# Hybrid decoder layer on eight cores: how normalised tokens are turned, where gate rows come from, and the order of ScalarE's and VectorE's work

## The chip, the cores and the metric

The kernel runs on the 8 cores of one Trainium2 chip. Each core takes 2 of the 16 sequences, and all cores read the same weights; there is no traffic between cores. The metric is the device time of the slowest core in microseconds. A core has a matrix engine (TensorE, PE in the rows), a vector engine (VectorE, DVE), an activation engine (ScalarE, ACT), GpSimd (POOL) and SyncE (SP), which here only issues transfers; each works through its own instructions in order and waits on semaphores for the others. "PEld" in the rows is TensorE's weight load, which lies beside its matmuls.

## The reference

One decoder layer: a half-step SwiGLU, then a mix of windowed attention and gated linear attention (GLA), then a second half-step SwiGLU. Each part is fed by a normed, modulated copy of the residual `h`, and its output is scaled by a gate vector of the sequence:

```python
mod = silu(c) @ w_mod + b_mod            # (B, 9*1024): shift, scale, gate for each part
u = modulate(rms_norm(h, g_ffn1), sh1, sc1)
h = h + 0.5 * (1 + gt1) * swiglu(u, ffn1_w1, ffn1_w3, ffn1_w2)
u = modulate(rms_norm(h, g_mix), sh2, sc2)
h = h + (1 + gt2) * token_mixing(u, w_in, ...)     # attention, GLA, merge, w_out
u = modulate(rms_norm(h, g_ffn2), sh3, sc3)
h = h + 0.5 * (1 + gt3) * swiglu(u, ffn2_w1, ffn2_w3, ffn2_w2)
```

`rms_norm` is over the 1024 channels of a token; `modulate(h, shift, scale)` is `h * (1 + scale) + shift` by channel. Inside `token_mixing`, GLA's decay comes from a low-rank pair: `u @ w_down` (1024 to 16), then `@ gla_gate_up` (16 to 512).

## The kernel before

**Data.** `h` is held in SBUF with tokens on partitions (16 tiles of 128 tokens by 1024 channels, `f32`). All products read `u`, the normed copy in `bf16` with channels on partitions: `u[:, dc, token]`, 8 channel chunks by 2048 tokens. Four groups of 512 tokens (`ts`, or `g` in a norm) are the unit of the products: 8 matmuls of 128x128 weights on 512 tokens make one PSUM bank. Weights come as `f32` in 1 MB transfers (0.5 MB in attention) into two staging buffers `stg`, and GpSimd casts them to `bf16` into slots; the cast waits for the last matmul on the slot's old weight, and the load after next waits for the cast.

**A norm** (`l` = 0, 1, 2 for FFN 1, mixing, FFN 2; 16 tiles per sequence). For each tile `tt`, ScalarE squares and sums `h` (`nsq`, into one of four buffers `tmp4` to `tmp7`, called `xs`), and after four tiles takes the reciprocal root (`nrr`). VectorE multiplies the four tiles by it (`nmul`, 128x1024 to `bf16`, in `xs` again). TensorE turns each tile with 8 transposes of 128x128 (`turn`, line 960), 32 for a group, into all four banks of one half of PSUM. ScalarE and VectorE then write two chunk pairs of `u` each (`uset`), which is where scale and shift are applied.

**Gate rows.** The factor `0.5 * (1 + gate)` is folded into `w2` and `w_out` when GpSimd casts them (lines 1637 and 1644), and for that it must lie as a row of 1024 numbers on every partition (`gsh`, two buffers). `modG` leaves it with channels on partitions. For each `(l, b)`, VectorE builds a diagonal (`diag`), TensorE multiplies an all-ones `f32` matrix with it (`rows`, 4 matmuls for each half row), and VectorE copies it out of PSUM (`rowc`).

**Low-rank product** (`gd`): four jobs, one for each token group, 8 matmuls with a weight of 16 columns on 512 tokens each. Their outputs stand at PSUM partitions 0, 32, 64 and 0.

**Order.** Function `lay_out` lists all jobs with planned durations, a lag per engine and ring buffers; `Planner.run` simulates them and so fixes each engine's order once, at build time. Dense products stand in a stream of which TensorE may take any of the next 10; all other jobs go by earliest planned start. What is written out is in that order on each engine, SyncE's transfers among them, with semaphore waits in between. A planned duration that is wrong delays nothing by itself, but an engine that reaches a job whose input is late stands, and so does everything behind it. The modulation products of `w_mod` (`mod`, 36 tiles of 256 columns) are spread over the first FFN of sequence 0, three after each pair of hidden tiles and three after each token group of the last round.

Of the kernel before, what the change touches and what calls it, by code (L numbers as in the profile page):

```python
# [12 lines left out]
P = 128  # L13
S = 2048
D = 1024
DC = 8
# [18 lines left out]
FIRST = (4, 5, 6, 7, 0, 1, 2, 3)  # L35
FINAL = [False]
# [108 lines left out]
class Planner:  # L145
# [24 lines left out]
    def run(self):  # L170
# [55 lines left out]
        while done < total:  # L226
            best = None
            for e in self.LAG:
# [11 lines left out]
                for j, c in cand:  # L240
                    s = start_of(j)
                    if s is None:
                        continue
                    k = (s, c, j.ready if c < 5 else 0.0, j.n)
                    if first is None or k < first[0]:
                        first = (k, j)
                if first and (best is None or first[0][0] < best[0][0]):
# [4 lines left out]
            s, j = best[0][0], best[1]  # L252
# [22 lines left out]
            for f in follow.get(j.name, ()):  # L275
                f.left -= 1
                f.ready = max(f.ready, up if f.eng != j.eng or j.name[0] == "y" else j.end + (0.0 if j.eng in ("PE", "SP") else 0.13))
# [5 lines left out]
def lay_out():  # L283
# [10 lines left out]
                   rs=tmp[4:6], sg=tmp[6:8], th=tmp[0:2], m2=tmp[2:4], dg=tmp[0:2])  # L294
# [15 lines left out]
    def ask(w, us=3.7, cast=1.86, ring="wmix", after=()):  # L310
# [17 lines left out]
    def norm(l, b, tt, after):  # L328
        g = tt // 4
        J("ACT", ("nsq", l, b, tt), 1.06, after, takes=[("xs", ("xs", l, b, tt))], cls=1)  # L330
        if tt % 4 == 3:
            J("ACT", ("nrr", l, b, g), 0.5, [("nsq", l, b, t) for t in range(tt - 3, tt + 1)], cls=1)
            for t in range(tt - 3, tt + 1):
                J("DVE", ("nmul", l, b, t), 0.85, [("nrr", l, b, g)], cls=1)
                J("PE", ("turn", l, b, t), 0.46, [("nmul", l, b, t), ("turn", l, b, t - 1) if t % 4 else None],
                  takes=[("hi", ("turn", l, b, g, i)) for i in range(4)] if t % 4 == 0 else [], frees=[("xs", l, b, t)])
            for i in range(4):
                J("DVE" if i % 2 else "ACT", ("uset", l, b, g, i), 0.9 if i % 2 else 1.35, [("turn", l, b, tt), ("modA", l), ("modset", 12 * l + i)],
                  frees=[("turn", l, b, g, i)], cls=1)

    def mod(t):
# [4 lines left out]
        if t % 12 == 11:  # L346
            J("DVE", ("modG", t // 12), 0.17, [("modset", t)])

    def rows(l, b):
# [6 lines left out]
        for hf in range(2):  # L356
            J("DVE", ("diag", l, b, hf), 0.6, [("modG", l)] + old, takes=[("dg", ("dg", l, b, hf))], cls=2)
            J("PE", ("rows", l, b, hf), 0.9, [("diag", l, b, hf)], takes=[("lo", ("rows", l, b, hf))], frees=[("dg", l, b, hf)])
            J("DVE", ("rowc", l, b, hf), 0.6, [("rows", l, b, hf)], frees=[("rows", l, b, hf)], cls=2)

    def ffn(l, b):
        first = l == 0 and b == 0
        back = []
        if first:
            back = list(range(12, 24))
# [1396 lines left out]
```

## Time and profile before

| | us |
|---|---|
| three runs | 3278.7, 3316.6, 3612.6 |
| median of the runs | 3316.6 |
| the profiled execution, device time | 3280.25 |
| its slowest core, first to last instruction | 3278.7 |
| its other cores | 3267.6 to 3277.1 |
| TensorE busy / not busy in the span | 3180.0 / 98.7 |
| VectorE, ScalarE, GpSimd busy | 1484.7, 1071.8, 874.1 |

The profile is that of the slowest core. A busy engine had at least one instruction under way; matmul records overlap, since the next starts some 0.2 us after the last while each is recorded as 0.38 us long. The idle time of an engine counts only where that engine is on the chain of work that ends last.

### The profile page before, as it was taken

The page shows a single profiled execution, that of the slowest core. Times are in us where ns is not written, and L with a number is a line of the kernel's source. Part 1 is how long each engine was busy: PE and PEld are TensorE (multiplying, and loading weights), DVE is VectorE, ACT ScalarE, POOL GpSimd, SP SyncE. Part 2 cuts the span into 40 slices and gives each one's busy share as a digit, 9 for nine tenths or more (in the row PEclk, how much of TensorE's full clock was granted, in tenths as well). Part 3 has the DMA queues.
Part 4 walks back from the last instruction along what each step waited for, and adds up shares of the span by engine and source line. Part 5 has one row for each costly group of instructions (what it writes and reads, how often), then busy time and mean ns, then how long its engine had stood idle before and what let it go on. Part 6 is the DMA issues. An engine that isn't in the chain of part 4 may idle for free.

```text
span 3278.7 us, 52467 instructions; the slowest of 8 cores (3267.6 to 3278.7 us)
## 1 busy us (share of the span) xinstructions
PE 3180.0 (97%) x18529; PEld 1600.2 (49%) x18529; DVE 1484.7 (45%) x2258; ACT 1071.8 (33%) x1812; POOL 874.1 (27%) x798
## 2 busy tenths in 40 slices
PE   4999999999999999999999999999999999999999
PEld 2444444556654444444444444455566444444444
DVE  3333344677653452343343334447776444433233
ACT  4210034676642331110341110457766232301101
POOL 1333241113524361231230241010154244402310
PEclk9999999999999999999999999999999999999999
DMA  9544341212115451231550250021211335502511
GB/s 269 161 142 137 121 154 52 59 47 78 53 58 161 142 180 65 78 121 46 180 205 2 78 167 26 1 59 46 79 53 56 106 126 175 170 4 74 167 39 78
DMA packets 286628, 329.06 MB, mean 100 GB/s; under 512 B 8322, under 2 KB 258680, under 8 KB 286376
## 3 DMA queue, kind: packets, MB, share of 16 engines
q1 hardware_dynamic: 285664, 325.21, 31.5%
q8 instruction: 158, 2.59, 0.3%
q14 instruction: 94, 0.77, 0.1%
q10 hardware_dynamic: 712, 0.49, 0.1%
HBM read 308.90 MB, written 16.78 MB: 99 GB/s over the span
## 4 chain that ended last, share of the span: by engine, by line
PE 87%; DMA 4%; DVE 2%; ACT 2%; issue 2%; POOL 1%; SPq 1%; DVEq 0%; ACTq 0%; POOLq 0%
PE ps L894 86%; DMA stg<-ffn_w 2%; ACT tmp L1151 1%; PE ps L960 1%; SPq L1687 1%; DMA h<-x 1%; POOL arena L1637 1%; DMA stg<-w_mod 1%; DVE arena L1336 1%; DVE tmp L1336 1%; POOL arena L1650 1%; DVE arena L1328 0%; DMA y<-h 0%; ACT half L1151 0%; DVE tmp L1332 0%
## 5 line engine op out<-in xcount | busy, mean ns | idle before, releaser
L894 PE MATMUL ps<-u,wb 128*128 128x512 bf16 x4608 | 1062.1, 379 | 14.5 <-DVE arena L1336 8.2
L894 PE MATMUL ps<-u,arena 128*128 128x512 bf16 x3904 | 867.3, 380 | 12.9 <-POOL arena L1650 10.2
L1151 ACT ACTIVATE half<-ps 128x512 bf16<-128x512 f32 x512 | 301.3, 595 | 1473.8 <-PE ps L894 1468.6
L894 PE MATMUL ps<-arena 128*128 128x512 bf16 (+4 forms) x3688 | 724.5, 357 | 8.0 <-DVE tmp L1336 4.0
L894 PEld LDWEIGHTS ps<-u,wb 128*128 128x128 bf16 x4608 | 440.1, 98 | 550.1 <-issue 47.2
L1328 DVE TENSOR_TENSOR arena<-ps,half 128x512 bf16<-128x512 f32 x352 | 243.3, 691 | 898.6 <-PE ps L894 887.6
L894 PEld LDWEIGHTS ps<-u,arena 128*128 128x128 bf16 x3904 | 382.1, 98 | 474.3 <-issue 21.1
L1328 DVE TENSOR_TENSOR h<-ps,h 128x512 f32<-128x512 f32 x576 | 398.1, 691 | 315.8 <-PE ps L894 315.5
L1650 POOL CAST wb<-stg 128x1024 bf16<-128x1024 f32 (+2 forms) x282 | 290.6, 1059 | 934.3 <-PE ps L894 812.0
L894 PEld LDWEIGHTS ps<-arena 128*128 128x128 bf16 (+1 forms) x3688 | 334.1, 100 | 364.8 <-issue 21.0
L1637 POOL TENSOR_TENSOR arena<-stg,gsh 128x512 bf16<-128x512 f32 x176 | 220.3, 1288 | 834.5 <-PE ps L894 805.4
L1650 POOL CAST arena<-stg 128x1024 bf16<-128x1024 f32 x148 | 153.1, 1063 | 310.0 <-DMA stg<-ffn_w 199.4
L894 PE MATMUL ps<-wb,u 128*128 128x128 bf16 (+1 forms) x2560 | 213.7, 242 | 8.1 <-DVE arena L1336 6.3
L1151 ACT ACTIVATE tmp<-ps 128x512 f32<-128x512 f32 x192 | 114.3, 598 | 325.3 <-PE ps L894 321.1
L894 PEld LDWEIGHTS ps<-wb,u 128*128 128x128 bf16 x2560 | 190.0, 111 | 37.1 <-issue 20.3
L1666 POOL TENSOR_SCALAR arena<-arena,tiny 128x256 bf16<-128x256 f32 x120 | 123.0, 1034 | 163.6 <-DVE arena L1336 95.1
L1151 ACT ACTIVATE tmp<-h 128x1024 bf16<-128x1024 f32 x96 | 101.3, 1056 | 192.1 <-DVE h L1328 128.0
L894 PE MATMUL ps<-arena,wb 128*128 128x512 bf16 x640 | 159.0, 379 | 0.3 <-POOL wb L1650 0.3
L1151 ACT ACTIVATE tmp<-tmp 128x512 f32<-128x512 f32 x176 | 111.1, 632 | 16.4 <-ACT tmp L1151 0.4
L894 PE MATMUL ps<-wb,arena 128*128 128x512 bf16 x512 | 113.2, 379 | 0.0
L1336 DVE SCALAR_TENSOR_TENSOR tmp<-cst,ps 128x512 f32<-128x512 f32 (+1 forms) x160 | 97.5, 648 | 29.9 <-PE ps L894 29.7
L1328 DVE TENSOR_TENSOR arena<-ps,tmp 128x512 bf16<-128x512 f32 x128 | 84.5, 686 | 45.8 <-ACT tmp L1151 28.5
(83 smaller groups left out, 1801.1 us busy)
## 6 DMA issues: line engine op xcount, KB each, us to landing
stg<-ffn_w SPq DMA_DIRECT2D x132, 1024.0 KB, 6.1
stg<-w_in SPq DMA_DIRECT2D x48, 1024.0 KB, 5.3
stg<-w_mod SPq DMA_DIRECT2D x28, 1024.0 KB, 6.3
stg<-w_in SPq DMA_DIRECT2D x52, 512.0 KB, 3.8
h<-x SPq DMA_DIRECT2D x32, 512.0 KB, 7.5
stg<-w_branch_gla SPq DMA_DIRECT2D x16, 1024.0 KB, 7.7
stg<-w_out SPq DMA_DIRECT2D x16, 1024.0 KB, 5.4
y<-h SPq DMA_DIRECT2D x32, 512.0 KB, 2.9
```

Of the source, the lines that this page charges most:

```text
L894: return eng.matmul(out=out, lhsT=lhsT, rhs=rhs, start=start, stop=stop)
L960: r = eng.transpose(out=bank16("turn", l, b, g, dc // 2)[:, o0:o0 + P], in_=src[:, dc * P:(dc + 1) * P], identity=ident_bf[:])
L1151: return eng.activation(out=out, in_=in_, func=func, bias=bias, scale=scale, accum_out=accum_out)
L1328: return eng.tensor_tensor(out=out, in0=in0, in1=in1, op=op)
L1336: return eng.scalar_tensor_tensor(out=out, in0=in0, scalar=s, in1=in1, op0=op0, op1=op1)
L1637: r = eng.tensor_tensor(out=w2buf[:, 2 * i + a, cs], in0=st[:, a * D + hf * TS:a * D + hf * TS + TS], in1=row_buf(l, b)[:, cs], op=ALU.mult)
L1650: r = eng.tensor_copy(out=slot(w)[:, o:min(o + D, size)], in_=st[:, o:min(o + D, size)])
L1666: eng.tensor_scalar(out=Sbf[:, cc % 8, :], in0=T_[cc % 2], scalar1=ebl[:, s % 3, c4:c4 + 1], scalar2=None, op0=ALU.mult).then_inc(ev["S"]. ...
L1687: eng.dma_start(out=pstage[FIRST.index(t)], in_=view(w_mod, t * 256, 256)).then_inc(landed[f"a{t}"].add(), 16)
```

## The change

It has four parts.

1. Norms `l` = 1 and 2 (not 0) turn their tiles by a transposing transfer that SyncE issues (`tr`): one per tile, 128x1024 `bf16` from `xs` straight into `u`. `uset` then works on `u` in place. The buffer `xs` is free when the transfer has landed.
2. Gate rows: `Gmod[:, l]` (both sequences, 16 rows) is transposed once per `l` on TensorE (`gT`), copied to SBUF, written to a small DRAM tensor `grow` in which each row of 1024 is contiguous (`gout`), and read back with a broadcast over partitions into `gsh` (`rows`, now a transfer).
3. The `gd` jobs of token groups 0, 1 and 2 are one job, in which the matmuls of the three groups alternate for each weight chunk; group 3 stays apart.
4. The planner: a job may be given a head start when candidates are ranked (`EARLY`, and a ScalarE job of class 0 that needs another function table); casts, `uset` and SyncE's lag have other planned durations; `mod` goes two after each pair and four after each token group of the last round.

```diff
+GD = ((0, 1, 2), (3,))
-    LAG = dict(PE=0.27, ACT=0.21, DVE=0.21, POOL=0.22, SP=2.0)
+    LAG = dict(PE=0.27, ACT=0.21, DVE=0.21, POOL=0.22, SP=2.2)
+    EARLY = dict(tr=3.0, bias=0.6, qkn=0.6, T=0.6)
-                    k = (s, c, j.ready if c < 5 else 0.0, j.n)
+                    early = self.EARLY.get(j.name[0], 0.0)
+                    if e == "ACT" and c == 0 and self.SETS.get(j.name[0], table) != table:
+                        early = self.TABLE
+                    k = (s - early, c, j.ready if c < 5 else 0.0, j.n)
...
-                J("PE", ("turn", l, b, t), 0.46, [("nmul", l, b, t), ("turn", l, b, t - 1) if t % 4 else None],
-                  takes=[("hi", ("turn", l, b, g, i)) for i in range(4)] if t % 4 == 0 else [], frees=[("xs", l, b, t)])
+                if l:
+                    J("SP", ("tr", l, b, t), 1.3, [("nmul", l, b, t)], frees=[("xs", l, b, t)])
...
-        for hf in range(2):
-            J("DVE", ("diag", l, b, hf), 0.6, ...)
-            J("PE", ("rows", l, b, hf), 0.9, ...)
-            J("DVE", ("rowc", l, b, hf), 0.6, ...)
+        J("SP", ("rows", l, b), 1.9, [("gout", l)] + old)
...
-                        for _ in range(3):
+                        for _ in range(2):
                             t = back.pop(0)
                             ask(("wmod", t), ring="wffn")
...
-                        for t in range(24 + 3 * ts, 27 + 3 * ts):
+                        for t in back[4 * ts:4 * ts + 4]:
...
+    grow = nc.dram_tensor("grow", [3, DC, NB, P], F32, kind="Internal").ap()
...
+                    eng.transpose(out=bank(*job)[0:DC * NB, 0:P], in_=Gmod[:, l, :, :].rearrange("p n b -> p (n b)"),
+                                  identity=ident32[:])
...
                     for kc in range(DC):
-                        r = mm(bank(*job)[pb:pb + 16, :], wv[:, kc, :], u[:, kc, ts * TS:(ts + 1) * TS], kc == 0, kc == DC - 1)
+                        for ts in GD[g]:
+                            pb = 32 * (ts % 3)
+                            r = mm(bank(*job)[pb:pb + 16, :], wv[:, kc, :], u[:, kc, ts * TS:(ts + 1) * TS], kc == 0, kc == DC - 1)
...
                 elif kind == "uset":
-                    q.wait_ge(*ev["ps"]("turn", l, b, 4 * g + 3))
+                    if l:
+                        for tt in range(4 * g, 4 * g + 4):
+                            q.wait_ge(*turned(l, b, tt))
...
+                elif kind == "tr":
+                    q.wait_ge(*ev["nmul"](l, b, tt))
+                    eng.dma_start_transpose(out=u[:, :, tt * P:(tt + 1) * P], in_=t32("xs", l, b, tt)[:].bitcast(BF16))
```

How this moves instructions. TensorE at the start of attention in sequence 0, before (`u,wb` are products of `u` with a q or k weight, `bd_bf` the sum of squares of a head, `L960` the transposes of token group 3 of the mixing norm):

```order
L894 MATMUL ps<-u,wb2 128x512 x8
L894 MATMUL ps<-half5,bd_bf 128x512
L894 MATMUL ps<-u,wb3 128x512 x8
L894 MATMUL ps<-half4,bd_bf 128x512
L960 MATMUL ps<-ident_bf,tmp4 128x128 x8
L960 MATMUL ps<-ident_bf,tmp5 128x128 x8
L894 MATMUL ps<-u,wb3 128x512 x8
L894 MATMUL ps<-half5,bd_bf 128x512
L960 MATMUL ps<-ident_bf,tmp6 128x128 x8
L960 MATMUL ps<-ident_bf,tmp7 128x128 x8
```

Of the change, the same place:

```order
L914 MATMUL ps<-u,wb1 128x512 x16
L914 MATMUL ps<-half4,bd_bf 128x512
L914 MATMUL ps<-u,wb1 128x512 x8
L914 MATMUL ps<-half4,bd_bf 128x512
L914 MATMUL ps<-u,wb3 128x512 x8
L914 MATMUL ps<-half5,bd_bf 128x512
L914 MATMUL ps<-u,wb3 128x512 x8
```

The transposes are gone. Nine q and k products now stand ahead of the first that reads token group 3; before there were eight.

SyncE's queue some 60 us earlier, in the last round of that FFN, before (the last `w_mod` loads and the first of attention; each waits for the cast of the load before the last):

```order
L1682 DMA stg1<-w_mod 128x8x256
L1682 DMA stg0<-w_mod 128x8x256
L1682 DMA stg1<-w_in 128x8x128
L1682 DMA stg0<-w_in 128x8x128
L1682 DMA stg1<-w_in 128x8x128
```

Of the change (token groups 1 and 2 of the mixing norm; each `DMA_TRANSPOSE` waits for VectorE's product of its tile):

```order
L1728 DMA_TRANSPOSE u<-tmp4 128x8x128
L1728 DMA_TRANSPOSE u<-tmp5 128x8x128
L1728 DMA_TRANSPOSE u<-tmp6 128x8x128
L1728 DMA_TRANSPOSE u<-tmp7 128x8x128
L1701 DMA stg0<-w_mod 128x8x256
L1701 DMA stg1<-w_in 128x8x128
L1701 DMA stg0<-w_in 128x8x128
L1701 DMA stg1<-w_in 128x8x128
L1728 DMA_TRANSPOSE u<-tmp4 128x8x128
L1728 DMA_TRANSPOSE u<-tmp5 128x8x128
L1728 DMA_TRANSPOSE u<-tmp6 128x8x128
```

There are 16 such groups of four transfers in the program, among the same weight loads in the same order.

## Rows read from the trace of the kernel before

**Rows 1.** The page: busy time, share of the span and instructions of each engine.
```profile
PE 3180.0 (97%) x18529; PEld 1600.2 (49%) x18529; DVE 1484.7 (45%) x2258; ACT 1071.8 (33%) x1812; POOL 874.1 (27%) x798
```

**Rows 2.** Busy time by stretch: us; PE, PEld, DVE, ACT, POOL; granted clock, DMA share, GB/s.
```profile
0.00:80.00 80.00, 33.40 (x288) 19.09 (x289) 23.59 (x63) 36.49 (x53) 8.77 (x12) 1.00 0.90 268
...
560.00:640.00 80.00, 73.71 (x628) 43.26 (x629) 49.98 (x72) 55.31 (x99) 8.32 (x8) 1.00 0.16 43
...
1280.00:1360.00 80.00, 80.00 (x372) 36.15 (x370) 29.92 (x44) 6.57 (x11) 11.86 (x10) 1.00 0.08 27
```

**Rows 3.** Groups by line and shape: count, busy us, mean ns, idle before.
```profile
L1151 ACT ACT_TABLE_LOAD x47 | 60.3, 1283 | 26.7 <-DVE smallT L1355 18.3 <-PE ps L894 7.0
...
L960 PE MATMUL ps<-ident_bf,tmp 128*128 128x128 bf16 x768 | 53.6, 223 | 3.5 <-DVE tmp L1332 3.1
...
L894 PE MATMUL ps<-arena 64*128 64x256 bf16 x216 | 28.4, 328 | 3.0 <-DVE tmp L1336 2.7
...
L894 PE MATMUL ps<-u,wb 128*16 128x512 bf16 x64 | 15.1, 379 | 0.0
...
L894 PE MATMUL ps<-tmp,ones 128*128 128x128 f32 x96 | 12.4, 279 | 0.7 <-DVE tmp L1328 0.3 <-DVE h L1328 0.2 <-issue 0.2
...
L894 PEld LDWEIGHTS ps<-u,wb 128*16 128x16 bf16 x64 | 5.1, 89 | 7.8 <-issue 1.7
```

**Rows 4.** The chain that ended last, in time: start, us, what (one turned group).
```profile
455.36 1.79 PE ps L960 x32
```

**Rows 5.** Timeline as attention of sequence 0 begins: last group's `nmul`, `uset`, a product.
```profile
561.03 1.42 DVE L1332 TENSOR_SCALAR tmp<-h,tiny 128x1024 bf16<-128x1024 f32 x2 [0.21 <-ACT tiny L1151]
...
567.59 1.43 ACT L1151 ACTIVATE u<-ps,modT,Amod 128x512 bf16<-128x512 bf16 x2
...
571.20 1.44 ACT L1151 ACTIVATE u<-ps,modT,Amod 128x512 bf16<-128x512 bf16 x2
...
575.04 1.89 PE L894 MATMUL ps<-u,wb 128*128 128x512 bf16 x8 [1.12 <-DVE arena L1336]
```

**Rows 6.** DMA issues: names, count, KB each, median us from issue to landing.
```profile
stg<-w_in SPq DMA_DIRECT2D x48, 1024.0 KB, 5.3
...
stg<-w_in SPq DMA_DIRECT2D x52, 512.0 KB, 3.8
...
stg<-w_in SPq DMA_DIRECT2D x2, 64.0 KB, 2.2
```

**Rows 7.** The page: DMA queue, packets, MB, share of 16 engines over the span.
```profile
q1 hardware_dynamic: 285664, 325.21, 31.5%
```

**Rows 8.** Timeline between the halves of a merge: `nmul`, last `nsq`, first tanh.
```profile
1083.14 1.41 DVE L1332 TENSOR_SCALAR tmp<-h,tiny 128x1024 bf16<-128x1024 f32 x2
...
1093.73 1.06 ACT L1151 ACTIVATE tmp<-h 128x1024 bf16<-128x1024 f32 x1 [0.31 <-DVE h L1328]
...
1096.88 0.60 ACT L1151 ACTIVATE tmp<-ps 128x512 f32<-128x512 f32 x1
```

**Rows 9.** Timeline of TensorE: one score step and one low-rank job.
```profile
746.05 0.39 PE L894 MATMUL ps<-arena 64*128 64x256 bf16 x4
746.38 1.89 PE L894 MATMUL ps<-u,wb 128*16 128x512 bf16 x8
```

**Rows 10.** Timeline of TensorE, FFN 1 of sequence 0: a stall and who ended it.
```profile
312.00 18.21 PE L894 MATMUL ps<-u,arena 128*128 128x512 bf16 x70 [4.80 <-POOL arena L1650]
```

**Rows 11.** Busy time by stretch (columns as in rows 2), before and after that stall.
```profile
300.00:312.00 12.00, 7.20 (x77) 3.93 (x75) 2.08 (x10) 1.19 (x2) 6.07 (x6) 0.97 0.80 253
312.00:325.00 13.00, 13.00 (x47) 5.34 (x48) 1.38 (x2) 1.79 (x3) 6.07 (x6) 0.77 0.68 219
```

**Rows 12.** Timeline: first gate row's products, first cast of `w2`, its first use.
```profile
122.37 2.02 PE L894 MATMUL ps<-tmp,ones 128*128 128x128 f32 x16
...
125.34 9.82 POOL L1637 TENSOR_TENSOR arena<-stg,gsh 128x512 bf16<-128x512 f32 x8 [12.66 <-DVE gsh L1399]
...
150.13 41.60 PE L894 MATMUL ps<-arena 128*128 128x512 bf16 x192
```

More of the change, by code:

```diff
@@ L308, in lay_out, with ask @@
     asked = []
-    def ask(w, us=3.7, cast=1.86, ring="wmix", after=()):
+    def ask(w, us=3.7, cast=1.98, ring="wmix", after=()):
         if ("load", w) in pl.jobs:
@@ L637, in merge @@
                 for hf in range(2):
-                    ask(("wo", b, th, dh, hf), us=3.7, cast=4.49, after=[("rowc", 1, b, 0), ("rowc", 1, b, 1)])
+                    ask(("wo", b, th, dh, hf), us=3.7, cast=4.9, after=[("rows", 1, b)])
             for t8 in range(8):
@@ L927, in _ @@
                     r.then_inc(ev["ps"].add("mod", t), 1)
-                elif kind == "rows":
+                elif kind == "gT":
+                    l, = k
+                    q.wait_ge(*ev["modG"](l))
                     gone(q, *job)
-                    out = bank(*job)
-                    q.wait_ge(*ev["diag"](*k))
-                    for a in range(4):
-                        r = mm(out[:, a * P:(a + 1) * P], ones32[:], t32("dg", *k)[:, a * P:(a + 1) * P], True, True)
-                    r.then_inc(ev["ps"].add(*job), 1)
+                    eng.transpose(out=bank(*job)[0:DC * NB, 0:P], in_=Gmod[:, l, :, :].rearrange("p n b -> p (n b)"),
+                                  identity=ident32[:]).then_inc(ev["ps"].add(*job), 1)
                 elif kind in ("a", "b"):
@@ L1378, in _ @@
                     r.then_inc(ev["modA"].add(l), 1)
+                elif kind == "gTc":
+                    l, = k
+                    q.wait_ge(*ev["ps"]("gT", l))
+                    eng.tensor_copy(out=gTs[l], in_=bank("gT", l)[0:DC * NB, 0:P]).then_inc(ev["gTc"].add(l), 1)
                 elif kind == "modG":
@@ L1407, in _ @@
                     l, b, g, i = k
-                    q.wait_ge(*ev["ps"]("turn", l, b, 4 * g + 3))
+                    if l:
+                        for tt in range(4 * g, 4 * g + 4):
+                            q.wait_ge(*turned(l, b, tt))
+                    else:
+                        q.wait_ge(*ev["ps"]("turn", l, b, 4 * g + 3))
                     q.wait_ge(*ev["modA"](l))
@@ L1631, in _ @@
                         opened(w)
-                        for hf in range(2):
-                            q.wait_ge(*ev["rows"](l, b, hf))
+                        q.wait_ge(*landed["row"](l, b))
                         for a in range(2):
@@ L1640, in _ @@
                         b, th, dh, hf = w[1:]
-                        for i in range(2):
-                            q.wait_ge(*ev["rows"](1, b, i))
+                        q.wait_ge(*landed["row"](1, b))
                         for a in range(4):
```

124 lines of the change are left out of this document (71 added, 53 removed).

## The prediction, made before the changed kernel was run

> **What bounds the kernel now.** First the page's busy times: TensorE is busy for 3180.0 of 3278.7 us, and no other engine for half of the span [rows 1]. Then the busy time by stretches of 80 us, to see where the other 98.7 us lie: 46.6 in the first 80 us, where transfers run at 268 GB/s; in the FFN and merge stretches TensorE is busy for 80.00 of 80 us; at the start of attention it is busy for 73.71, beside a ScalarE that is busy for 55.31 [rows 2]. Then the chain that ended last: it runs along TensorE, and a group's 32 transposes stand on it with 1.79 us [rows 4]. So in FFN and merge each microsecond taken from TensorE comes off the time, as long as nothing new makes it wait; in attention only a part of it does.
>
> **The change part by part.** The sum is made against the profiled execution's own time, 3280.25 us. That is 0.05% over the lowest of the three runs and 1.1% under their median.
>
> *Transposes.* Norms 2 and 3 turn 2 x 2 x 16 = 64 tiles, 512 of the 768 transposes [rows 3]. A group of 32 costs 1.79 us on the chain, 0.056 each [rows 4], so 64 tiles are 28.7 us. Eight of these tiles stand at the two starts of attention, where TensorE has gaps anyway [rows 2]: 3.6 us that may bring nothing. Taken: -25.1, bounds -22 and -29.
>
> *Gate rows.* 96 `f32` records are gone. Sixteen in a row take 2.02 us, the last of them 0.28, so 0.116 each [rows 12, 3]: -11.1 us. Three transposes of 16 rows come in, two such records each: +0.7. VectorE loses 24 operations that nobody waits for. What replaces them is late by design: a small write and a broadcast read one after the other, each at least 2.2 us as a 64 KB load takes [rows 6], against VectorE's path. It matters once: GpSimd's first cast of `w2` waited for the row [rows 12] and would wait some 4 us more. The first product of that weight starts at 150.1 us, 24.8 us after the cast began; three casts of 4.9 us (half of the 9.82 shown) lie between, so 10 us of cover, and 0. Without that cover it would cost 4 us, once.
>
> *Low-rank products.* 64 matmuls, 0.216 us apart (1.89 less 0.38, over 7) [rows 9, 3]. In the interleaved job the three groups write different partition ranges. This trace has one case of neighbours that use different parts of the array, the scores on half the rows: 4 of them with 256 columns take 0.39 us together, one alone 0.33, while in series (0.108 apart) they would take 0.65 [rows 9, 3]. If the column parts overlap likewise, three matmuls cost what their three weight loads cost, 3 x 0.089 = 0.267 instead of 0.648 us [rows 3], and 16 such triples save 6.1 us. Bounds 0 and 6.1; taken -6.1, since the scores row is the nearest. The Trainium skill (TensorEngine Tiling (Array Packing), Key Properties) says that different tiles can load weights and multiply in parallel; by it alone a triple would take 0.216 and the saving be 6.9.
>
> *Modulation products two after each pair.* FFN 1 of sequence 0 has a stall of 4.80 us at 312 us, ended by a cast behind a weight load [rows 10]. DMA is 0.80 busy ahead of it, and behind it the granted clock is 0.77 for 13 us, so part of that stretch at the lower of its two levels: 0.23 x 13 = 3.0 us [rows 11]. One megabyte less for each pair, 0.8 x 4 = 3 us of transfer (5.3 less 2.2) [rows 6], should remove most of both. Bounds 0 and -7.8; taken -6.
>
> *Order on ScalarE and VectorE.* Counting changes of function set in the built order gives 47 before, which is the profile's number of table loads, and 57 in the change: 10 x 1.28 = 12.8 us more on an engine that is busy a third of the time [rows 1, 3]. They stand at the norms of FFN 2 and at the start, behind TensorE's 80.00 of 80 us. Taken 0; uncovered, 12.8. The head starts at the scores, `qkn` and `T` can move some of attention's gaps (6.3 us in the first 80) either way: 0, bounds -5 and +5.
>
> *Transposing transfers.* No row shows one. A tile is 256 KB in 1024 runs of 256 B. Let s be the time from one landing to the next. Below, 256 KB of a large load cost (5.3 - 2.2) / 4 = 0.8 us; the 512 KB loads, also 1024 runs but of 512 B, add 1.6 us to the 2.2 of a small one [rows 6]. Above, if the turning made 32 B pieces, there would be 8192, and a packet here occupies one of 16 engines for 0.315 x 16 x 3278.7 / 285664 us = 58 ns [rows 7]: 30 us. I take 1.5, by the row with as many runs. The Trainium skill (Advanced Engine Details and Errata, DGE: Hardware vs Software) calls transposes through hardware descriptor generation the worse of two ways, which speaks against the change and is the slow rival below.
>
> Two covers bound s. At the start of attention the last group's first `nmul` ends at 561.7; four landings end at 563.9 + 4s; `uset` took 5.05 us from its start to its end between other work; its first reader stood at 575.04 [rows 5] and now has one more product ahead, some 3 us: s up to 2.3. With s = 1.5 `u` is ready at 575. Between the halves of a merge the first `nmul` ends at 1083.8, and the `nsq` of the last tile, at 1093.7, needs the fourth buffer, with the tanh right behind it in ScalarE's queue [rows 8]: s up to 1.9, or 2.8 with the 3.5 us that TensorE can run ahead through its banks. Behind a waiting `uset` or `nsq` stand `silu` and tanh, and behind those TensorE. Behind a waiting transfer on SyncE stand weight loads, which mostly wait for slots themselves. A broadcast row or a load just ahead can add 2 to 4 us at single groups. Taken: +3 in all, 1.5 for each start of attention.
>
> Sum: -25.1 - 11.1 + 0.7 - 6.1 - 6 + 3 = -44.6; 3280.25 - 44.6 = 3235.6, taken as 3235.
>
> **The rivals.**
> - *Waits take the place of the work (3273).* s is a little over the covers, about 2.8, or loads ahead of the transfers delay them: 16 groups, 12 without a long cover, 4 x (2.8 - 2.5) x 12 = 14 us; the head starts cost 5, the `mod` stall stays (+6), the extra table loads are uncovered (+12.8). For it: ScalarE runs in order and gets a new kind of wait. Against: FFN stretches have a ScalarE that is busy for 7 of 80 us [rows 2].
> - *The transposing transfers are slow (over 3346).* The place is the `uset` and `nsq` of those 12 groups. Each microsecond of s over 2.5 costs 48 us. At s = 6 it is 3235 + 168 = 3403; at s = 30, 4555. From s = 4.8 on the kernel is over 2% slower. For it: no row has a turned transfer, and pieces under 512 B have no row of their own. Against: 512 KB in 512 B pieces lands in 3.8 us [rows 6], and DMA is 0.16 busy at the start of attention [rows 2].
> - *More than that is gained (3207).* The stretches of attention, 6.3 us idle in 80, tighten by 10 of their some 30 us with the new order, the whole 7.8 of the `mod` stall and 28.7 of the transposes come, and the first 80 us lose, say, 12 of their 46.6, since in the new order ScalarE's first `silu` stands ahead of more of the norm's jobs.
> - *The low-rank products don't overlap*: 3241, inside the forecast.
>
> **How the numbers follow.** The forecast has 0.56, the first rival 0.17, the slow one 0.15, the larger gain 0.12. Predicted is 3235. The range is 3205 to 3310: below, the larger gain; above, the first rival and s up to 4; what is left out is most of the slow rival. The forecast's own range is 3220 to 3255. 2% of 3280 is 66 us, about what a measurement of this kernel can tell from no change: faster means under 3214, slower over 3346. Faster has 0.20 (the larger gain, and 0.08 for a comparison whose runs scatter by 1%), slower 0.15, within 2% 0.65.
>
> **What would show each step right or wrong.** TensorE: 256 records of line 960's kind left, no `f32` products with `ones`, busy time near 3135, and idle time no higher than 98.7. The interleaved job: 24 matmuls in about 2.4 us (parallel) or 5.3 (series). Transfers: issue to landing of a turned tile near 3.7 us, and the four of a group 1.5 apart; s over 2.5 would show as `uset` waiting for `u` transfers and TensorE for ScalarE. The stall at 312 us: gone or under 1.5 us, with the clock at 1.00. The number of table loads: 57. The prediction is wrong if TensorE waits for `u` at the start of attention for over 5 us, or if the weight loads behind waiting transfers come late, which would show as waits for casts.

## The result, and the profile after

The changed kernel takes 3267.4 us (median of 20 executions) where the kernel before, run beside it, takes 3283.8. The comparison itself is a ratio of 0.9946, 95% interval 0.9931 to 0.9961, or 18 us less. The forecast was 3235, a gain of 44.6 us. Executions in which a die was granted a lower clock than the other are left out of all ratios; where few others remain, the interval is wide or there is none.

The profile of the changed kernel: the page's busy times, groups by line and shape (as in [rows 3]), and DMA issues (as in [rows 6]).

```profile
PE 3146.1 (96%) x17924; PEld 1559.5 (48%) x17924; DVE 1463.2 (45%) x2237; ACT 1090.1 (33%) x1822; POOL 862.5 (26%) x798
```
```profile
L1172 ACT ACT_TABLE_LOAD x57 | 73.1, 1283 | 37.0 <-DVE smallT L1381 18.5 <-PE ps L914 17.1
L979 PE MATMUL ps<-ident_bf,tmp 128*128 128x128 bf16 x256 | 19.9, 237 | 8.7 <-DVE tmp L1358 8.6
L914 PE MATMUL ps<-u,wb 128*16 128x512 bf16 x64 | 7.6, 379 | 0.0
L952 PE MATMUL ps<-ident,Gmod 128*16 128x128 f32 x3 | 0.8, 273 | 0.0
```
```profile
gsh<-grow SPq DMA_DIRECT2D x6, 512.0 KB, 6.5
u<-tmp SPq DMA_TRANSPOSE x64, 3.2
```

TensorE's span is 3262.5 us here, busy for 3146.1. The 512 transposes and the `f32` products are gone, and the low-rank products take half of what they took [rows 3]. But busy time fell by 34, not by 45, and idle time rose from 98.7 to 116.4 us.

Part of the first difference is the clock. In the busy time by stretch (columns as in [rows 2]) the changed kernel shows stretches at the lower of TensorE's two levels, 1.2 instead of 2.4 GHz, where the profiled core of the kernel before showed 1.00. The mean granted clock of the profiled core is 0.992, before 0.998; 0.006 x 3262 = 20 us of lost full-speed time, part of it in stretches with little work.

```profile
0.00:80.00 80.00, 31.07 (x270) 18.46 (x271) 22.55 (x60) 36.58 (x52) 8.80 (x12) 0.83 0.90 267
```
```profile
684.00:691.00 7.00, 5.46 (x20) 2.60 (x21) 3.82 (x6) 2.20 (x5) 0.00 (x0) 0.52 0.00 0
```
```profile
685.54 3.57 PE L914 MATMUL ps<-u,wb 128*128 128x512 bf16 x8 [2.24 <-DVE arena L1362]
```

The profiled core overstates this. In the kernel before, three of the other cores show 0.85 to 0.87 in the first 80 us too, and the median over the eight cores is 0.9975 before and 0.995 after, which is 8 us. (The other cores of the kernel before took 3267.6 to 3278.3 us; the table above stops at 3277.1.) What attention shows is there in every core: from 679 to 692 us the granted clock is 0.74 to 0.88 in all eight cores of the changed kernel and 1.00 in all eight of the kernel before. On the profiled core it falls while TensorE stands for 2.24 us, waiting for VectorE; the eight products behind that wait took 3.57 us, where eight take 1.89 elsewhere.

Where the time went is seen best by landmarks. TensorE's products come in the same sequence of stages in every kernel, so the timeline gives each stage's first or last product a time, and the **lead** of a kernel is that time in the kernel before less that in its own. The columns are profiled executions, each of its slowest core, so a difference of 2 or 3 us between two columns can be chance; "transfers alone", "interleaved alone" and "best" are experiments below. The gated part is what lies between the end of the low-rank products and the merge.

| landmark (time before, us) | changed | transfers alone | interleaved alone | best |
|---|---|---|---|---|
| first product of `w2` (150.1) | -2.8 | 0.4 | -1.8 | 1.5 |
| attention of sequence 0 begins (556.4) | 9.9 | 2.0 | 1.1 | 13.9 |
| low-rank products begin (746.4) | 4.8 | 0.4 | 1.1 | 13.8 |
| low-rank products end (756.0) | 9.2 | 0.4 | 6.1 | 13.8 |
| merge begins (975.0) | 4.0 | 0.4 | -7.5 | 8.5 |
| FFN 2, first product of `w2` (1303.4) | 11.7 | -1.7 | -11.1 | 16.0 |
| attention of sequence 1 begins (2147.3) | 23.4 | 1.9 | -8.1 | 29.8 |
| low-rank products begin (2346.6) | 16.4 | 2.1 | -7.9 | 30.2 |
| low-rank products end (2356.2) | 20.8 | 2.1 | -2.8 | 30.2 |
| merge begins (2575.5) | 12.8 | 0.5 | -18.4 | 25.3 |
| end (3274.9) | 16.2 | -4.4 | -16.6 | 25.6 |

Outside attention and the gated parts the lead grows by 12.7, 7.7, 11.7 and 3.4 us, and by 4.4 in each low-rank product: 44.3 us, as much as the whole sum of the forecast. That the totals agree so well is in part luck, since the last merge brings 3.4 where its share of the sum is some 9 (a quarter of the transposes and one gate row), and other stretches bring more than theirs. The start loses 2.8, the two attentions 5.1 and 7.0, and the gated parts 5.2 and 8.0: 28 us given back.

### The profile page after: what moved, and what is told of

The parts are those of the page before. It is cut to its first block, busy times and chain, and to the rows that moved or that the text cites. A ratio compares the mean times of both kernels' runs of the same rounds, so it can differ in the third digit from the quotient of the medians.

```text
span 3262.5 us, 51268 instructions; the slowest of 8 cores (3251.2 to 3262.5 us)
## 1 busy us (share of the span) xinstructions
PE 3146.1 (96%) x17924; PEld 1559.5 (48%) x17924; DVE 1463.2 (45%) x2237; ACT 1090.1 (33%) x1822; POOL 862.5 (26%) x798
## 4 chain that ended last, share of the span: by engine, by line
PE 86%; ACT 4%; issue 3%; DMA 2%; DVE 2%; SPq 1%; POOL 1%; ACTq 0%; DVEq 0%; POOLq 0%
PE ps L914 86%; ACT tmp L1172 2%; ACT half L1172 1%; DMA stg<-ffn_w 1%; SPq L1706 1%; DVE arena L1362 1%; ACT L1172 1%; DMA stg<-w_mod 1%; POOL arena L1657 1%; DVE arena L1354 1%; DVE tmp L1358 0%; ACT u L1172 0%; PE ps L979 0%; DMA u<-tmp 0%; DMA y<-h 0%
## 5 line engine op out<-in xcount | busy, mean ns | idle before, releaser
L914 PE MATMUL ps<-u,wb 128*128 128x512 bf16 (+1 forms) x4480 | 1029.0, 380 | 27.2 <-DVE arena L1362 20.3
L914 PE MATMUL ps<-u,arena 128*128 128x512 bf16 x4032 | 896.3, 380 | 8.6 <-ACT half L1172 4.2
L914 PEld LDWEIGHTS ps<-u,wb 128*128 128x128 bf16 (+1 forms) x4480 | 427.2, 98 | 552.0 <-issue 61.5
L914 PEld LDWEIGHTS ps<-u,arena 128*128 128x128 bf16 x4032 | 393.5, 98 | 486.2 <-issue 20.4
L1669 POOL CAST wb<-stg 128x1024 bf16<-128x1024 f32 (+1 forms) x286 | 292.2, 1049 | 936.9 <-PE ps L914 794.8
L1362 DVE SCALAR_TENSOR_TENSOR arena<-ps,smallT,tmp 128x512 bf16<-128x512 f32 x96 | 72.0, 749 | 73.8 <-ACT tmp L1172 72.8
```

Source lines behind the costliest of these rows:

```text
L914: return eng.matmul(out=out, lhsT=lhsT, rhs=rhs, start=start, stop=stop)
L1362: return eng.scalar_tensor_tensor(out=out, in0=in0, scalar=s, in1=in1, op0=op0, op1=op1)
L1669: r = eng.tensor_copy(out=slot(w)[:, o:min(o + D, size)], in_=st[:, o:min(o + D, size)])
```

## Experiments

All were timed beside the kernel before. A difference of 0.001 is 3.3 us, and the intervals are some 0.0012 to either side unless given; so a difference between two such kernels is known to some 0.0018, or 6 us. Every edit here but the last of the low-rank ones also makes the planner lay out all engines anew. What a run shows is therefore the worth of a part together with the order that comes with it.

### The order on ScalarE and VectorE

Four kernels take head starts out of the changed one (and a fifth, below, adds to that). No head start but that of the transfers:

```diff
-    EARLY = dict(tr=3.0, bias=0.6, qkn=0.6, T=0.6)
+    EARLY = dict(tr=3.0)
-                        early = self.TABLE
+                        early = 0.0
```


> The changed kernel with the old order rule on ScalarE and VectorE: no head start for `bias`, `qkn` and `T`, and none for a ScalarE job that needs another function set. The transfers keep their 3.0. Theory A (the head starts give back what the transposes bring: between the first scores and the end of the gated part the changed kernel's lead over the kernel before falls from 9.6 to 4.0 us in sequence 0 and from 20.1 to 12.8 in sequence 1): 8 to 14 us under the changed kernel, 3254 to 3260, TensorE idle near 105 instead of 116.4, table loads 47. Rival B (the order is innocent, the loss has another cause, such as the casts' slots or the clock): within 3 us of 3267 or above it, TensorE idle at 113 or more.

Measured: 1.0007. Without only the function-set rule (the second pair of lines):

> The changed kernel without the head start of a ScalarE job that needs another function set; `bias`, `qkn` and `T` keep theirs. Table loads fall from 57 to 47. Theory A (the three head starts do the harm, the table loads lie behind TensorE): within 4 us of 3267. Rival B2 (the table loads are uncovered): 12.8 us less on ScalarE come off the time in part, so 5 to 12 us less, 3255 to 3262, and the loss at the start of the kernel (lead +1.0 at the first product of FFN 1, -4.6 at the last transpose) is gone.

Measured: 0.9973. Without only the three (the first pair):

> The changed kernel without the head starts of `bias`, `qkn` and `T`; the one for function sets stays. Theory A: nearly all of the gain of the run without any head start, so 3254 to 3262, and the lead over the kernel before keeps its value of 9.6 us from the first scores to the end of the gated part to within 2 us. Rival B: within 3 us of 3267 or above it, with the same fall of the lead in the middle of attention.

Measured: 0.9970. Theory A falls, as a sum: each of these two pieces taken out makes the kernel slower, by 9, by 8, and together by 20 us. Rival B foresaw "or above", but not for its reason, since the order is not innocent. Without the head starts nothing is left of the gain; but nothing is left of it without the transfers either (below), so these worths can't be added up. By the landmarks the order does opposite things. Without the function-set rule `w2` begins at 147.8 instead of 152.9, 5 us earlier, but each second half of a merge and each start of FFN 2 loses. Without the three heads attention keeps its lead (7.7 us from its first landmark to the low-rank products), and the gated part loses 17.6 instead of 5.2. TensorE's waits from 540 to 745 us, in the changed kernel and without the three heads:

```profile
PE ps L914 <- DVE arena L1362: 12.1, 19, 2.2
```
```profile
PE ps L914 <- DVE arena L1362: 7.7, 15, 1.2
```

In the kernel before the same view gives 7.7 us in 14 waits. The stretch at the lower clock is gone too: from 640 to 735 us all eight cores show 1.00 without the three heads. So I took out `bias` and `qkn` and kept `T`, and then also kept the function-set rule from the first six columns of FFN 1:

```diff
-    EARLY = dict(tr=3.0, bias=0.6, qkn=0.6, T=0.6)
+    EARLY = dict(tr=3.0, T=0.6)
```
```diff
-                    if e == "ACT" and c == 0 and self.SETS.get(j.name[0], table) != table:
+                    if e == "ACT" and c == 0 and self.SETS.get(j.name[0], table) != table and not (
+                            j.name[:3] == ("silu", 0, 0) and j.name[3] < 6):
```


> The changed kernel without the head starts of `bias` and `qkn`; `T`, the transfers and the function sets keep theirs. Theory D (the four head starts do opposite things: `bias` and `qkn` cost 5.5 us of lead in the attention of sequence 0 and 7.4 in that of sequence 1, `T` brings 12 and 10 between the low-rank products and the end of the gated part): 13 us under the changed kernel, 3254, with the lead over the kernel before constant to 1 us through attention and falling by 3 to 6 in the gated part. Rival E (the three belong together, the gated part is good only with all three): no better than the run without the three, 3277, the gated part losing 16 us.

> As the run with `T`'s head start alone, and the head start for function sets is also left out for the `silu` jobs of the first six columns of FFN 1 of sequence 0, where the lead over the kernel before fell by 5.2 us. Theory D: 5 us under that run, 3249, ratio to the kernel before 0.989, with the first product of `w2` near 148 us. Rival: the 5 us come back at the next wait (the weights of the first round arrive no earlier), so no gain.

Measured: 0.9951 and 0.9936 (0.9921 to 0.9950). The start's loss is real, 3 us of lead at the first product of `w2` here and 5 without the rule at all. The step from the first to the second is 5 us, barely within what these intervals can tell. Theory D's time (3254) falls, and rival E too; D's reading of attention holds: with the second kernel the lead is flat in attention, 11.8 at both landmarks, but the gated part then gives back 11.7 and 12.9 us instead of 5.2 and 8.0. In sequence 0 attention, low-rank products and gated part together lose 5 to 13 us in all variants of the change; what one half saves the other spends. Why the planner's order falls out so is not shown.

### The transposing transfers

Undone in the changed kernel (norms 2 and 3 turned on TensorE as norm 1 is; all `if l` branches of `tr`, `uset` and `xs` take the old side), and then done alone in the kernel before, with their own head start of 3.0, the new planned durations of `uset`, and nothing else:

```diff
-                if l:
+                if l > 9:
                     J("SP", ("tr", l, b, t), 1.3, [("nmul", l, b, t)], frees=[("xs", l, b, t)])
                 else:
                     J("PE", ("turn", l, b, t), 0.46, ...
```


> The changed kernel with norms 2 and 3 turned by TensorE again, as norm 1 is, all else kept. 512 transposes come back. Theory A (the transfers bring what was forecast, -25.1 of work less about 3 of waits): 18 to 26 us over the changed kernel, 3285 to 3293, TensorE busy near 3171. Rival C (waits for transposing transfers and the weight loads behind them ate the gain): within 8 us of 3267, with TensorE busy 25 us longer and idle 17 us or more shorter.

> The kernel before with norms 2 and 3 turned by transfers, and nothing else of the change (old order, old `mod` spacing, gate rows on TensorE). Theory H (the transfers bring 25 us of work and need the function-set rule: without it the runs lost 5.5 to 7 us in the second half of each merge and 1 to 7 at FFN 2): 0 to 12 us under the kernel before, with waits of TensorE for ScalarE in the second half of the merge. Rival I (transfers alone bring what was forecast, something else in the change gives it back): 19 to 25 us under the kernel before.

Measured: 0.9999 and 1.0003 (0.9992 to 1.0015). In the change the transfers are worth 0.0053, 17 us give or take 6: just under theory A's 18 to 26, and well over rival C's 8. Alone they are worth nothing, and rival I falls. The trace of the transfers alone shows how: ScalarE, then SyncE's queue, then TensorE at the start of FFN 2.

```profile
1214.94 1.06 ACT L1163 ACTIVATE tmp<-h 128x1024 bf16<-128x1024 f32 x1 [7.47 <-DMA u<-tmp]
...
1216.70 1.06 ACT L1163 ACTIVATE tmp<-h 128x1024 bf16<-128x1024 f32 x1 [0.61 <-DMA u<-tmp]
...
1218.92 1.06 ACT L1163 ACTIVATE tmp<-h 128x1024 bf16<-128x1024 f32 x1 [1.07 <-DMA u<-tmp]
...
1219.98 2.91 ACT L1163 ACTIVATE u<-u,modT,Amod 128x512 bf16<-128x512 bf16 x4
...
1225.93 1.08 ACT L1163 ACTIVATE half<-ps 128x512 bf16<-128x512 f32 x2
```
```profile
1083.51 5.37 SPq L1718 DMA_TRANSPOSE u<-tmp  x4
...
1207.06 0.37 SPq L1704 DMA_DIRECT2D stg<-ffn_w  x1
1208.45 8.01 SPq L1718 DMA_TRANSPOSE u<-tmp  x4
```
```profile
1215.39 7.07 PE L906 MATMUL ps<-u,arena 128*128 128x512 bf16 x32
1226.78 18.46 PE L906 MATMUL ps<-u,arena 128*128 128x512 bf16 x74 [4.32 <-ACT half L1163]
```

There are four `xs` buffers, a group fills all of them, and each comes free only when its transfer has landed. The first `nsq` of the last group (1214.94) waits 7.47 us for the first landing, some 6.5 us after its issue, with a weight load issued just ahead; SyncE is at the four transfers for 8.01 us here, 2.0 each, where it is at those of the quickest group (1083.51) for 5.37, 1.3 each. The `nsq` that they release start 1.8 and 2.2 us apart. So the mechanism of theory H holds, at the edge of its range. The first `silu` stands behind four `nsq` and two `uset` jobs, and TensorE behind that `silu`. In the merge it is the same with a tanh, 2.46 us, though with no load just ahead of the quick group: there the first `nsq` stands for 4.61 us. After the wait for the tanh, eight products take 3.42 instead of 1.89 us, at the lower clock. In the changed kernel the function-set rule puts a `silu` in among the `nsq` jobs, with its table load, and TensorE waits 0.97 us:

```profile
1207.84 1.04 ACT L1172 ACTIVATE tmp<-h 128x1024 bf16<-128x1024 f32 x1
...
1208.99 1.28 ACT L1172 ACT_TABLE_LOAD   x1
1210.28 0.60 ACT L1172 ACTIVATE half<-ps 128x512 bf16<-128x512 f32 x1
```
```profile
1211.02 3.61 PE L914 MATMUL ps<-u,arena 128*128 128x512 bf16 x16 [0.97 <-ACT half L1172]
```

That rule added to the transfers alone:

> The kernel before with the transposing transfers and the head start of ScalarE's jobs that need another function set, nothing else. Theory K (the transfers bring their work only if `silu` and tanh come early enough on ScalarE to leave TensorE busy while a turned group lands; with the transfers alone TensorE waited 2.46 us for a tanh in a merge and 4.32 us for a `silu` at FFN 2): both waits gone, 12 to 20 us under the kernel before, ratio 0.994 to 0.996, the start of the kernel 3 to 5 us late. Rival (the rule helps only beside the other parts): ratio within 0.001 of the 1.0003 of the transfers alone.

Measured: 1.0036 (1.0008 to 1.0064), and the lowest of its executions, 3278.3, is that of the kernel before. Its forecast of 12 to 20 us less missed. Its trace is of an execution of 3425.9 us, of which these readings are from before 2000 us (granted clock 0.99 from 1080 to 1240 us, and 0.81 only behind 2575). There the merge's wait is 0.27 instead of 2.46 us, the first product of `w2` is 4.4 us late, and at FFN 2 the `silu` still falls behind the waiting `nsq` jobs:

```profile
1223.09 1.37 PE L908 MATMUL ps<-u,arena 128*128 128x512 bf16 x4 [4.33 <-ACT half L1165]
```

So theory K holds for the merge only: the rule takes away the wait there, leaves the one at FFN 2, and costs at the start. Why the plan reaches one and not the other is not shown.

### The low-rank products

Apart again in the changed kernel (`GD = ((0,), (1,), (2,), (3,))`), and interleaved alone in the kernel before (`GD = ((0, 1, 2), (3,))` with its jobs):

> The changed kernel with the low-rank products one after another again, four jobs of eight matmuls. Theory F (interleaving takes 4.6 us off each low-rank product, of which the chain of gates behind it, which now starts on its first 512 tokens only when all three are done, gives some back): 5 to 9 us over the changed kernel, 3272 to 3276. Rival G (the interleaved job is what costs the gated part its 4 to 6 us): within 3 us of 3267 or under it, and the gated part ends with more lead than it starts with.

> The kernel before with the low-rank products of the first three token blocks interleaved in one job, and nothing else. Theory F2 (TensorE saves 4.6 us at each of the two products, but the chain of gates behind them, over ScalarE and VectorE, sets the end of the gated part and starts its first block later, so the gain is given back there): lead over the kernel before of 4.5 us at the end of the low-rank products and of -3 to 0 at the first product of the merge; in all 0 to 6 us slower than the kernel before. Rival: the saving stays, 7.5 to 9 us faster.

Measured: 0.9937 (0.9923 to 0.9950), and 1.0061 (1.0047 to 1.0074). Within the change the interleaving costs 3 us, which is within the intervals, where it should have brought 6, which is not: theory F falls, and rival G's figure came. The leads show where: with the products apart the gated parts lose 0.5 and gain 1.7 us, instead of losing 5.2 and 8.0, and the 4.4 us in each low-rank product are missing. In the kernel before, theory F2's 0 to 6 us of loss and its rival's gain both missed. The interleaved products are fast: the timeline has 24 matmuls in 1.90 us, where before needed 1.89 us for eight [rows 9].

```profile
745.26 1.90 PE L897 MATMUL ps<-u,wb 128*16 128x512 bf16 x24
```

That is (1.90 - 0.38) / 7 = 0.217 us for a triple, and the lead jumps by 5. And yet the kernel is 20 us slower, nearly all of it in the gated parts, which lose 13.6 and 15.6 us. TensorE's waits from 745 to 930 us, in the kernel before and in this one:

```profile
PE ps L894 <- DVE arena L1328: 1.9, 3, 1.0
```
```profile
PE ps L897 <- DVE arena L1333: 8.3, 11, 1.9
PE ps L897 <- POOL arena L1671: 2.1, 3, 0.8
```

Is it that the chain of gates of token group 0 ("block 0" in the expectations) now waits for the triple, or the order of all that follows? That group alone first, then groups 1 to 3 interleaved (`GD = ((0,), (1, 2, 3))`), in the kernel before and in the best one:

> The kernel before with the low-rank product of token block 0 alone first, and those of blocks 1, 2 and 3 interleaved in one job. The same saving on TensorE as with blocks 0 to 2 interleaved. Theory F2 (what costs is that the gate chain of block 0 waits for the triple): the 20 us are gone and the ratio is 0.996 to 1.001. Rival L (the chain is not late; the planner's order of the VectorE and ScalarE jobs falls out worse once the four jobs are two): ratio 1.004 to 1.007 as with blocks 0 to 2 (1.0061).

> The fastest kernel so far (0.9917: the change with its four low-rank products apart, without the head starts of `bias` and `qkn` and without the function-set rule at the first norm), now with block 0 alone and blocks 1 to 3 interleaved. Theory F2: 0 to 4 us under it, ratio 0.990 to 0.992. Rival L: 5 us over it, as with blocks 0 to 2 interleaved (0.9936).

Measured: 1.0052 (1.0037 to 1.0067) and 0.9918 (0.9904 to 0.9933). The first speaks for rival L: an early group 0 does not help the kernel before. The second does not: it came out where F2 had it (0.990 to 0.992), not 5 us over. Its leads say why it is even with the best kernel and not faster: 18.5 us at the begin of the low-rank products and 23.5 at their end, but 12.8 at the merge, so the gated part loses 10.7 where that of the best kernel loses 5.3. The 5 us saved are spent there again. Last, the same interleaving with the plan left at four jobs, so that no engine's order changes (the three groups also get a PSUM bank each instead of one for all):

```diff
-                    b, ts = k
...
+                    part = {0: (0, 1, 2), 3: (3,)}.get(g, ())
...
+                        for ts in part:
+                            r = mm(bank("gd", b, ts)[pb:pb + 16, :], ...
+                            if kc == DC - 1:
+                                r.then_inc(ev["ps"].add("gd", b, ts), 1)
```


> The kernel before with the low-rank products of blocks 0 to 2 interleaved at the place of the first, each in its own bank and with its own signal; the plan still knows four jobs, so every engine keeps the order of before. Theory L (only the new order costs): the 20 us are gone; TensorE's saving of 4 to 5 us per sequence comes in part, since the stretch also hangs on VectorE: ratio 0.997 to 1.000. Rival M (the interleaving itself costs, by gates that come in a burst or by the time that the first block waits): ratio 1.003 or more, with waits of TensorE for VectorE of 7 us in the gated part of sequence 0 instead of 1.9.

> The fastest kernel (0.9917, low-rank products apart) with its blocks 0 to 2 interleaved in the same way, order kept. Theory L: 0 to 8 us under it, ratio 0.989 to 0.992. Rival M: over 0.994.

Measured: the first has two executions to compare, 3281.6 and 3285.6, beside 3277.2 to 3283.2 for most of the kernel before, and no ratio; the second has 0.9910 (0.9878 to 0.9942), which cannot be told from the 0.9917 of its base (below). In the trace of the first, TensorE's waits for VectorE in the same stretch are back at 1.7 us (1.9 before), not at rival M's 7:

```profile
PE ps L894 <- DVE arena L1332: 1.7, 3, 1.0
```

Most of the 20 us is gone, so the order cost it and not the products on TensorE; that the one shared bank had a part in it is not excluded. But none of the 4 to 5 us per product comes either. The timeline shows the saved time turned into waits, for a bank ahead of the job and for an exponential behind it:

```profile
748.39 1.90 PE L894 MATMUL ps<-u,wb 128*16 128x512 bf16 x24 [0.62 <-DVE arena L1455]
...
752.82 0.56 PE L894 MATMUL ps<-half,arena 128*128 128x128 bf16 x6 [1.65 <-ACT half L1155]
```

### Gate rows, modulation products, the plan's numbers

The gate rows through DRAM, alone in the kernel before:

> The kernel before with the gate rows through DRAM, nothing else. By the forecast's term: 96 records of 0.116 us less three transposes, 10.4 us under the kernel before, ratio 0.9968. Rival (the broadcast reads or the new order of loads delay casts, as the whole change showed at the first cast of `w2`, which waited 18.7 instead of 12.7 us): 0 to 5 us under it, with a new wait of TensorE for a cast.

Measured: 0.9957 (0.9918 to 0.9997), 14 us less, between 1 and 27. The forecast's 10.4 lies within. In the profiled execution the last product comes 10.5 us earlier than before, in the median of the eight cores.

Three modulation products after each pair again, in the changed kernel:

```diff
-            back = list(range(12, 36))
+            back = list(range(12, 24))
...
-                    if first:
-                        for _ in range(2):
+                    if back:
+                        for _ in range(3):
...
-                        for t in back[4 * ts:4 * ts + 4]:
+                        for t in range(24 + 3 * ts, 27 + 3 * ts):
```


> The changed kernel with three modulation products after each pair of columns of FFN 1 again. As forecast (a stall of 4.80 us and the lower clock behind it, 3.0 us, are what the new spacing takes away, less what it adds later): 5 to 8 us over the changed kernel, 3272 to 3275, with a wait of TensorE for a cast near 310 us. Rival (the stall hangs on the order of the loads around the gate rows, not on three against two): within 2 us of 3267 and no such wait.

Measured: 0.9991 (0.9967 to 1.0015). The stall is back, 4.75 us where the changed kernel's longest in that stretch is 0.7, as in [rows 10]:

```profile
315.29 15.06 PE L914 MATMUL ps<-u,arena 128*128 128x512 bf16 x56 [4.75 <-POOL arena L1669]
```

The lead at the start of attention falls from 9.9 to 4.7, which is the term; the rest of the 15 us (give or take 9, where 5 to 8 were expected) comes later, and its cause stays open. The planner's numbers for casts and for the lag of a transfer, put back in the changed kernel:

```diff
-cast=1.98 ... cast=4.9 ... SP=2.2
+cast=1.86 ... cast=4.49 ... SP=2.0
```


> The changed kernel with the planner's old numbers for casts (1.86 and 4.49 instead of 1.98 and 4.9) and for the lag of a transfer (2.0 instead of 2.2). Theory: these only shift a few casts and loads, within 3 us of the changed kernel, 3264 to 3270. Rival J (the new numbers put attention and the gated part into a worse order: that stretch takes 9 to 13 us longer than before in the runs without head starts, against 1.5 us with the transfers alone): 6 to 12 us faster, 3255 to 3261, with attention and gated part of sequence 0 back near the 370 us of before from 374.8.

Measured: 0.9988 (0.9977 to 0.9999), 14 us slower. The theory of 3 us falls, and rival J is turned round: the new numbers are part of the gain. They had no term in the forecast at all.

### A faster kernel

The pieces that cost, or brought nothing, taken out together: low-rank products apart, no head start of `bias` and `qkn`, no function-set rule at the first norm.

> The changed kernel with the three harmful pieces out: low-rank products apart, no head start for `bias` and `qkn`, none for function sets at the first norm. If the pieces add (0.9937 with the products apart, 0.9936 with the other two, against 0.9946), the ratio is 0.992 to 0.993, 3257 to 3261. Rival (the head start of `bias` and `qkn` is what the four separate products need, since the gated part of that run lost 0.5 us only): 0.994 to 0.996.

Measured: 0.9917 (0.9903 to 0.9930), 3255 us: 10 us under the changed kernel, 27 under the one before, and as expected if the pieces add (0.992 to 0.993). Its page:

```profile
PE 3145.1 (97%) x17924; PEld 1558.8 (48%) x17924; DVE 1461.6 (45%) x2237; ACT 1082.9 (33%) x1820; POOL 863.9 (27%) x798
```

TensorE is busy for the same time as in the changed kernel, with 7.5 us more of low-rank work, in a span of 3253.1. The clock is hardly other: 0.993 on this core, and 0.995 in the median over all, as in the changed kernel.

## Why the prediction was wrong

The step that failed is the term for the order on ScalarE and VectorE, taken as 0 with bounds of -5 and +5. The work went as counted, and the lead that it brings came (44.3 us outside attention and the gated parts, against 44.6). But 28 us of it were given back at the start, in attention and in the gated parts, by orders for which the sum had no term.

- **Order on ScalarE and VectorE, 0.** The 57 table loads came as counted, but at the start they are not covered: 3 to 5 us, by two runs. ScalarE is on the path there, since the transposes of norm 1 wait 8.7 us in all, nearly all for VectorE's `nmul`, where those of all three norms waited 3.5 [rows 3]. The head starts of `bias` and `qkn` cost the 5.1 and 7.0 us in attention, which are gone in each kernel without them. The 5.2 and 8.0 in the gated parts came with the interleaved job; with the products apart they are a loss of 0.5 and a gain of 1.7. The head starts also bring something: they let `silu` and tanh pass waiting norm jobs, and they shorten the gated part, so that taking them all out costs 20 us more. An order on these engines was worth up to 20 us either way, four times the bound.
- **Low-rank products, -6.1.** On TensorE the triple took 0.217 us, less than the 0.267 I took for three weight loads. The Trainium skill (TensorEngine Tiling (Array Packing), Key Properties) says that different tiles load weights and multiply in parallel; the estimate made by it was 0.216, and the trace agrees. For the kernel's time the term was wrong in kind: I had called attention a stretch in which only a part of TensorE's saving counts [rows 2], and then counted this one whole. With the order that came with it, the job cost 20 us in the kernel before and about 3, or nothing, in the changed one; with the order kept it brought nothing that could be measured.
- **Transposes, -25.1, and transposing transfers, +3 of waits.** 512 transposes left and 256 stayed, and in the whole change the transfers are worth 17 of the 22 us that the two terms gave together, within what the intervals can tell. s was 1.3 for the quickest group shown and 2.0 behind a load, and the median from issue to landing is 3.2 us, so the slow rival was far off. In the change the function-set rule keeps most of the cover. The reasoning behind the cover was wrong, as the transfers alone show. I compared a landing in a quiet queue with the last `nsq` of a group and allowed "2 to 4 us at single groups"; the first `nsq` of the next group waits for the *first* landing, which behind a load comes 6.5 us after the issue (7.47 us of wait), and `silu` or tanh stands behind all four. TensorE waited 2.5 and 4.3 us at such places, and the transfers alone were worth 0. That is the rival "waits take the place of the work", by its own mechanism. The Trainium skill (Advanced Engine Details and Errata, DGE: Hardware vs Software) ranks this way of transposing as the worse of two; no run here has the other way, so none shows it, and this one took 3.2 us for 256 KB.
- **Gate rows, -10.4.** Consistent (14, between 1 and 27). GpSimd's first cast of `w2` waited 18.7 instead of 12.7 us [rows 12], 2 us more than forecast, and began 10.7 us later than before, so it used nearly all of the cover. TensorE did not wait for it.

```profile
136.04 9.83 POOL L1657 TENSOR_TENSOR arena<-stg,gsh 128x512 bf16<-128x512 f32 x8 [18.74 <-DMA gsh<-grow]
```

- **Modulation products, -6.** The stall is 0.7 instead of 4.80 us; taken back, it costs 5.2 us of lead at the start of attention. Right in size.
- **No term.** The planner's new numbers, 14 us, and the clock. In attention the changed kernel has a stretch at the lower level that the kernel before has not (684 us, above), so its wait there costs more than its length.
- The sum came out at 44.6 with a gain of 18. The time lies within the range and nearest to the first rival's 3273. That rival foresaw the uncovered loads and the head starts as a cost of 5, but its largest term, 14 us, is waits for transfers, and it kept the `mod` stall, which went; that it came nearest is in part luck.

## What to carry to other kernels

Where a plan decides the order, changing the number of jobs or the cost of one is a change to every engine's order: here new numbers in the plan moved the time by 14 us, and a job more or less by up to 20, which is more than most of the work removed. Test it by making the edit with the order kept. And when a transfer takes the place of an engine's work, follow the buffer that it frees: the reader that waits is the next *producer* into that buffer, and what is queued behind it.

## What the runs showed of the hardware

A transposing transfer of 128 x 1024 `bf16` lands 3.2 us after its issue in the median (a 512 KB plain load: 3.8, [rows 6]), and SyncE issues one after another every 1.3 us, 2.0 behind a load (5.37 and 8.01 us for four). Three groups of matmuls with 16 output rows each, on different partition ranges, run in the time of one, their weight loads included, also into three different banks (the runs with the order kept): 24 in 1.90 us. Behind a wait of 2.46 us in a merge, eight products took 3.42 instead of 1.89 us, at the lower clock level; behind one of 2.24 us in attention, eight took 3.57.
